# Expert ends normalised in one pass, and routers that read plainly normalised rows

## The edit

The gain and offset of the two norms ahead of the routers are moved into the routers' weights once, during the recurrent mixer: `w_route` is multiplied by the gain, and 16 small products add the offset's share to `b_route`. The routers then read rows that are only centred and divided by the deviation; VectorE makes the whole rows after them. At the end of the first expert layer the rows are normalised in one pass from PSUM, as the second layer already did; the gain and offset go into the turned tokens at once (ScalarE, and VectorE for the last quarter), and into the residual rows only after the short convolution. Gain and offset rows of six norms come by a DMA that writes all 128 partitions (two of 512 KB for each norm) in place of a 4 KB load and a broadcast on GpSimd. The first units of the short convolution are put in another order. In the S5 loop the product with the cosine moves from VectorE to GpSimd.

```diff
@@ SyncE @@
-                   (a["ln_g"][0, 1:2], 1), (a["ln_b"][0, 1:2], 1), (a["ln_g"][1, 1:2], 1), (a["ln_b"][1, 1:2], 1)]
+                   (a["ln_g"][0, 1:2], 1), (a["ln_b"][0, 1:2], 1), (a["ln_g"][1, 1:2], 1), (a["ln_b"][1, 1:2], 1),
+                   (a["ln_g"][0, 0:1], 1), (a["ln_b"][0, 0:1], 1), (a["ln_g"][1, 0:1], 1), (a["ln_b"][1, 0:1], 1)]
@@ GpSimd @@
+            def spread_rows(n, behind=None, count=2):
+
+                pool.wait_ge(*nth(behind or f"{ln_order[ln_order.index(n) - 1]}_normed", count))
+                for dst, src in zip((gain_bc, bias_bc), ln_rows[n]):
+                    pool.dma_start(dst, src.to_broadcast([P, D])).then_inc(S("rows_loaded"), 16)
...
             pool.wait_ge(*nth("down0", EXTRA + 1))
-            broadcast_rows("ffn0")
             load_s5()
...
             pool.wait_ge(*nth("sc_unit", SC_UNITS))
-            broadcast_rows("mix1")
+            spread_rows("ffn0", "mix0_normed", 3)
+            spread_rows("mix1", "ffn0_whole", 1)
             pool.wait_ge(*nth("down1", EXTRA + 1))
             broadcast_rows("ffn1")
...
+            spread_rows("s5")
...
+                nc.gpsimd.tensor_tensor(s5_q1[b], s5_h[b], s5_cos[:, 4 * g:4 * g + 4, :].unsqueeze(1).to_broadcast([P, 2, 4, NCH]), ALU.mult)\
+                    .then_inc(S("s5_q"), 1)
                 nc.gpsimd.tensor_tensor(s5_q2[b], s5_h[b], s5_turns_[:, 0:3:2, 4 * g:4 * g + 4, :], ALU.mult).then_inc(S("s5_q2"), 1)
...
-            broadcast_rows("mlp0")
-            broadcast_rows("mla")
+            spread_rows("mlp0")
+            spread_rows("mla")
@@ TensorE, the recurrent mixer's loop over its projections j @@
+                if j == 2:
+                    pe.wait_ge(*nth("route_loaded", 16 * 8))
+                    for l in range(2):
+                        for k in range(DC):
+                            mm = pe.matmul(ps[0:1, 1, 36 * l:36 * l + 36], par[:, k, 17 + 2 * l:18 + 2 * l], w_route[:, l, k, :],
+                                           start=(l == 0 and k == 0), stop=(k == DC - 1), skip_group_check=True)
+                    mm.then_inc(S("route_offset"), 1)
+                if j == 3:
+                    pe.wait_ge(*nth("route_scaled", 1))
                 if 2 <= j < 10:
                     lru_gates(j - 2)
@@ VectorE, the recurrent mixer's loop over its convolutions m @@
                 ins.then_inc(S("lru_conv"), 1)
                 dve.wait_ge(*nth("lru_conv", m + 1))
+                if m == 0:
+                    dve.wait_ge(*nth("route_offset", 1))
+                    V.tensor_tensor(b_route[0:1], b_route[0:1], ps[0:1, 1, 0:72].rearrange("p (l n) -> p l n", l=2), ALU.add)
+                    for l in range(2):
+                        ins = V.tensor_tensor(w_route[:, l], w_route[:, l], par[:, :, 16 + 2 * l].unsqueeze(2).to_broadcast([P, DC, NG + NE]),
+                                              ALU.mult)
+                    ins.then_inc(S("route_scaled"), 1)
@@ VectorE, mix_norm: the norms ahead of the routers @@
+                def whole_rows(i, b, m, scaled):
+
+                    if i == 0:
+                        dve.wait_ge(*(nth("rows_ready", 2) if n == "mix0" else nth("rows_loaded", 96)))
+                    dve.wait_ge(*nth(f"{n}_left", i + 1 + (b == 2)))
+                    link(V.tensor_tensor(hres[0:m, b, :], scaled, gain_bc[0:m, :], ALU.mult))
+                    V.tensor_tensor(hres[0:m, b, :], hres[0:m, b, :], bias_bc[0:m, :], ALU.add).then_inc(S(f"{n}_normed"), 1)
...
+                    V.tensor_scalar(scaled, x, mean_var[0:m, i, 0:1], mean_var[0:m, i, 3:4], ALU.subtract, ALU.mult)\
+                        .then_inc(S(f"{n}_left"), 1)
+                    whole_rows(i, b, m, scaled)
@@ VectorE, behind the short convolution @@
+            dve.wait_ge(*nth("rows_loaded", 64))
+            for b in (1, 2):
+                ins = V.tensor_tensor(hres[:, b, :], hres[:, b, :], gain_bc, ALU.mult)
+            link(ins)
+            for b in (1, 2):
+                ins = V.tensor_tensor(hres[:, b, :], hres[:, b, :], bias_bc, ALU.add)
+            ins.then_inc(S("ffn0_whole"), 1)
+            dve.wait_ge(*nth("ffn0_whole", 1))
             moe(1)
@@ VectorE, the end of the first expert layer @@
-                    V.scalar_tensor_tensor(out=x.rearrange("t (q n) -> t q n", q=4), in0=sums, scalar=mean_var[:, i, 0:1],
-                                           in1=gain_bc.rearrange("t (q n) -> t q n", q=4),
-                                           op0=ALU.subtract, op1=ALU.mult).then_inc(S("ffn0_taken"), 1)
...
+                    inverse_of(0)
+                    normed_half(0, 0, "ffn0_left")
+                    meta_deviations()
+                    normed_half(0, 1, "ffn0_normed")
...
@@ VectorE, the S5 loop @@
-                s5_by_cosine(g)
+            s5_last_turned(DC - 1)
```

More of the change, by code:

```diff
@@ L103, in first_and_second_block @@
         for kind in ("turned", "hT"):
-            share(kind, [(f"x_{kind}", 6)] + [(f"{n}_{kind}", 2 * len(b) - 2 * ((n, kind) == ("ffn1", "hT"))) for n, b in ln_blocks.items()])
+            share(kind, [(f"x_{kind}", 6)] + [(f"{n}_{kind}", 2 * len(b) - {"ffn0_hT": 1, "ffn1_hT": 2}.get(f"{n}_{kind}", 0)) for n, b in ln_blocks.items()])
         share("mixed", [(f"{n}_mixed", len(b)) for n, b in ln_blocks.items() if n.startswith("mix")])
@@ L133, in first_and_second_block @@
         share("meta_by_dve", [("meta_sum", 1), ("meta_square", 1), ("meta_normed", 1)])
-        share("left_normed", [(f"{n}_left", 1 + (n == "ffn1")) for n in ("mix0", "ffn0", "mix1", "ffn1", "mlp1")])
+        share("left_normed", [(f"{n}_left", {"mix0": 4, "mix1": 3, "mlp1": 1}.get(n, 2)) for n in ("mix0", "ffn0", "mix1", "ffn1", "mlp1")])
+        share("taken", [("ffn0_second", 1), ("second_hT", 2), ("s5_part", DC)])
+        share("by_pool", [("ffn1_whole", 2), ("s5_q2", DC - 1)])
         share("gated", [("lru_conv", 8), ("sc_joined", 12), ("s5_rotated", DC), ("glu_joined", GLU_UNITS)])
@@ L163, in first_and_second_block @@
         before = sb("before", [P, P])
-        par = sb("par", [P, DC, 16])
+        par = sb("par", [P, DC, 20])
         w_route = sb("w_route", [P, 2, DC, NG + NE])
@@ L471, in sc_factors, with turned_tokens @@
                     5: (t1, sc_s1), 6: (t2, sc_s2), 7: (t3, sc_s3)}[i]
+        def turned_tokens(m):
+            return ps[:, 6 + m // 4, P * (m % 4):P * (m % 4) + P]
         def turned_from(i, m):
@@ L479, in turned_to @@
             return hT[:, m, NMETA:T].rearrange("p (k c) -> p k c", k=CHUNK)[:, :, 32 * i:32 * i + 32]
+        scaled_rows = [work[:, 0:D], tmps[0], tmps[1]]
         xT = [region(DC * CAP * b, DC, CAP) for b in range(2)]
@@ L822, in _ @@
             nc.gpsimd.tensor_tensor(pool_pair[:, :], ones[:, 0:2], ones[:, 0:2], ALU.add)
[L824 to L838, removed]
+            pool.wait_ge(*nth("rows_ready", 4))
+            for i in range(2):
+                pool.wait_ge(*nth("ffn1_turned", 2 * i + 2))
+                link(nc.gpsimd.tensor_tensor(hres[:, i + 1, :], hres[:, i + 1, :], gain_bc, ALU.mult))
+                nc.gpsimd.tensor_tensor(hres[:, i + 1, :], hres[:, i + 1, :], bias_bc, ALU.add).then_inc(S("ffn1_whole"), 1)
+            pool.wait_ge(*nth("ffn1_whole", 2))
+            spread_rows("s5")
             def s5_by_sine(g):
@@ L868, in _ @@
                 nc.gpsimd.partition_broadcast(dst, dst[0:1, :], P).then_inc(S("attn_bc"), 1)
-            broadcast_rows("mlp1")
+            spread_rows("mlp1")
         @block.tensor
@@ L880, in transposes @@
                     if left:
-                        pe.wait_ge(*nth(left, i + 1 if n == "ffn1" else 1))
+                        pe.wait_ge(*nth(left, i + 1 if n.startswith("ffn") else 1))
                     elif hold:
@@ L1105, in moe, with turn_scaled @@
                 nb = len(blocks)
+                def turn_scaled(i):
+                    b = blocks[i]
+                    m = BLOCKS[b][1]
+                    for h in range(2):
+                        j = 2 * i + h
+                        pe.wait_ge(*nth(f"mix{l}_left", i + 1 + (h if b == 2 else 0)))
+                        if j >= 2:
+                            pe.wait_ge(*nth(f"mix{l}_hT", j - 1))
+                        for c in range(4):
+                            mm = pe.transpose(ps[:, j % 2, c * P:c * P + m], scaled_rows[b][0:m, (4 * h + c) * P:(4 * h + c + 1) * P],
+                                              ident[0:m, 0:m])
+                        mm.then_inc(S(f"mix{l}_turned"), 1)
                 def logits(i):
@@ L1119, in moe @@
                 if l == 0:
-                    pe.wait_ge(*nth("route_loaded", 16 * 8))
                     pe.wait_ge(*nth("consts", 6))
                 for i in range(nb):
-                    transposes(f"mix{l}", blocks, f"mix{l}_normed", only=i, left=f"mix{l}_left" if blocks[i] == 2 else None)
+                    turn_scaled(i)
                     if blocks[i] == 1:
```

(138 more changed lines are left out.)

70 lines of the change are left out of this document (16 added, 54 removed).

## What the kernel has to compute

```python
def layer_norm(x, g, b):
    y = (x - mean(x)) * rsqrt(var(x) + LN_EPS) * g + b

# first block
h = concatenate([meta, x])
h = layer_norm(ALPHA * h + rglru_mixer(h), ln_g[0, 0], ln_b[0, 0])       # "mix0"
h = layer_norm(ALPHA * h + hierarchical_moe(h), ln_g[0, 1], ln_b[0, 1])  # "ffn0"
h = layer_norm(ALPHA * h + shortconv_mixer(h), ln_g[1, 0], ln_b[1, 0])   # "mix1"
h = layer_norm(ALPHA * h + hierarchical_moe(h), ln_g[1, 1], ln_b[1, 1])  # "ffn1"
# hierarchical_moe: logits = h @ w_route + b_route choose a group of 8 experts and 2 of
# its experts for each token; each of the 32 experts: (silu(x @ w_gate) * (x @ w_up)) @ w_down

# second block
h = layer_norm(ALPHA * h + s5_mixer(h), ...)     # "s5": a diagonal complex recurrence, then a gated unit
h = layer_norm(ALPHA * h + sq_relu_mlp(h), ...)  # "mlp0"
h = layer_norm(ALPHA * h + mla_mixer(h), ...)    # "mla"
h = layer_norm(ALPHA * h + sq_relu_mlp(h), ...)  # "mlp1"
```

## Where the time went without the edit

| what | before |
|---|---|
| time, median of 3 | 1761.92 us |
| profiled execution, its own time | 1763.96 us |
| its span | 1762.0 us |
| PE busy | 1510.5 us (86%) |
| VectorE (DVE) busy | 931.6 us (53%) |
| GpSimd (POOL) busy | 100.2 us (6%) |
| DMA moved | 540.12 MB, mean 307 GB/s |
| chain that ended last | PE 56%, DMA 35%, DVE 5% |

### One profiled run, no edit

One profiled execution on the slowest core, in us unless ns is written; L12 is line 12 of the kernel. 1 busy time (PEld: TensorE's weight loads), 2 busy tenths in 40 slices (PEclk: granted clock), 3 DMA queues, 4 the chain that ended last, 5 costly groups with the idle time before them and its releaser, 6 DMA issues.

```text
span 1762.0 us, 33433 instructions
## 1 busy us (share of the span) xinstructions
PE 1510.5 (86%) x14947; PEld 1023.8 (58%) x14947; DVE 931.6 (53%) x1920; ACT 166.5 (9%) x393; POOL 100.2 (6%) x109
## 2 busy tenths in 40 slices
PE   8998968788767999896666666799999999999998
PEld 6755535454434896453333333489699446789843
DVE  6754334543234884334322212398977563897746
ACT  3310010000100101000100000121100002400000
POOL 2000100000000530000000000040000001000000
PEclk9999988888889999898888888899999999999999
DMA  9479999999999959999999999945454335345420
GB/s 310 185 321 415 393 413 426 426 426 426 427 426 417 385 207 366 413 424 428 427 427 427 427 427 427 416 155 205 157 192 176 141 114 183 128 146 190 157 82 24
DMA packets 80849, 540.12 MB, mean 307 GB/s; under 512 B 7456, under 2 KB 9568, under 8 KB 54336
## 3 DMA queue, kind: packets, MB, share of 16 engines
q1 hardware_dynamic: 78864, 531.19, 74.8%
q0 software_dynamic: 1808, 6.69, 1.0%
q10 hardware_dynamic: 32, 0.07, 0.0%
HBM read 531.63 MB, written 6.29 MB: 305 GB/s over the span
## 4 chain that ended last, share of the span: by engine, by line
PE 56%; DMA 35%; DVE 5%; issue 1%; SPq 1%; ACT 1%; POOL 0%; DVEq 0%; POOLq 0%; ACTq 0%
DMA ring<-in_moe_w_up 32%; PE ps L967 14%; PE ps L1572 11%; PE ps L991 9%; PE ps L1390 3%; DMA ring<-in_moe_w_down 3%; PE ps L903 3%; PE ps L1542 2%; PE ps L931 2%; PE ps L1651 1%; PE ps L999 1%; PE ps L1011 1%; PE ps L1032 1%; PE ps L946 1%; PE ps L1042 1%
## 5 line engine op out<-in xcount | busy, mean ns | idle before, releaser
L991 PE MATMUL ps<-ring,work 128*32 128x256 f32 x3584 | 298.7, 506 | 206.8 <-DMA ring<-in_moe_w_up 206.5
L991 PEld LDWEIGHTS ps<-ring,work 128*32 128x32 f32 x3584 | 163.1, 144 | 336.9 <-issue 309.0
L2231 DVE TENSOR_TENSOR rowb<-rowb,ps 128x128 f32<-128x128 f32 x64 | 18.4, 288 | 355.0 <-ACT rowb L1888 355.0
L967 PE MATMUL ps<-ring,work 128*128 128x512 f32 x312 | 139.5, 592 | 0.0
L1011 PE MATMUL ps<-ring,multi 128*32 128x256 f32 x1920 | 115.1, 379 | 1.4 <-DMA ring<-in_moe_w_down 1.3
L967 PEld LDWEIGHTS ps<-ring,work 128*128 128x128 f32 x312 | 59.0, 190 | 72.7 <-issue 72.7
L1572 PE MATMUL ps<-hT,ring 128*128 128x128 f32 x768 | 95.7, 275 | 0.7 <-ACT hT L1801 0.7
L967 PE MATMUL ps<-work 128*128 128x512 f32 x212 | 96.0, 592 | 0.0
L1572 PEld LDWEIGHTS ps<-hT,ring 128*128 128x128 f32 x768 | 90.6, 192 | 1.1 <-issue 1.1
L1011 PEld LDWEIGHTS ps<-ring,multi 128*32 128x32 f32 x1920 | 61.8, 110 | 43.3 <-DMA ring<-in_moe_w_down 2.2
L1032 PE MATMUL ps<-hres,rowb 128*32 128x256 f32 (+1 forms) x1240 | 84.5, 387 | 1.6 <-DVE rowb L2198 1.6
(11 more groups left out here) (633 smaller groups left out, 2244.6 us busy)
## 6 DMA issues: line engine op xcount, KB each, us to landing
ring<-in_moe_w_up SPq DMA_DIRECT2D x62, 2048.0 KB, 23.1
ring<-in_moe_w_gate SPq DMA_DIRECT2D x60, 2048.0 KB, 18.8
ring<-in_moe_w_down SPq DMA_DIRECT2D x58, 2048.0 KB, 24.0
ring<-in_w_ff SPq DMA_DIRECT2D x32, 2048.0 KB, 8.8
ring<-in_sc_w_in SPq DMA_DIRECT2D x6, 2048.0 KB, 23.2
ring<-in_ssm_w_glu SPq DMA_DIRECT2D x4, 2048.0 KB, 18.8
ring<-in_lru_w_in SPq DMA_DIRECT2D x3, 2048.0 KB, 17.5
ring<-in_lru_w_out SPq DMA_DIRECT2D x2, 2048.0 KB, 21.5
```

The source lines that it names most:

```text
L967: mm = pe.matmul(ps[:, product_bank[n][i], :], left[:, k, :], right[:, k, :], start=(j == 0 and k == 0), stop=(j == pieces - 1 and k == 1))
L991: mm = pe.matmul(ps[32 * q:32 * q + 32, bank, 0:256].rearrange("p (u n) -> p u n", u=2), x[:, k, :], gu[:, k, :, P * q:P * q + P], start=( ...
```

## Expected

TensorE was taken to bound the kernel before the first expert layer, then the expert weights' DMA. Terms 10.5 + 5 - 4.5 gave plus 11 us, so 1773 us, 8 times in 10 between 1765 and 1782.

## Measured

Slower: a run takes 1.5% more time than it did.

| what | before | after |
|---|---|---|
| time, median | 1761.55 us (4 runs, 1761.13 to 1763.7) | 1788.05 us (4 runs, 1786.55 to 1791.74) |
| ratio, with its 95% interval | | 1.015 (1.0138 to 1.0162) |
| profiled execution, its own time | 1763.96 us | 1787.18 us |
| its span | 1762.0 us | 1785.4 us |
| PE busy | 1510.5 us | 1510.6 us |

What follows compares the result with a forecast made beforehand.

Steps and rivals of the forecast that it cites:

- The early wait for the routers' weights: Recurrent mixer, after the third recurrent projection: TensorE waits for the routers' weights, second pair of gates at 38.4, plus 10.5 us.
- nothing gives the loss back: Stretch after the early wait: nothing later there has slack, so TensorE's early loss is kept to the end.
- The rows at the second router: Second router: two 1 MB spreads in turn with four passes between delay the second token block, plus 5 us.
- The gains: Three savings, at the first experts' end, in seven state groups and ahead of the gated unit: together minus 4.5 us.
- One pass less at the end of the first expert layer: Leaving the first experts takes one pass less, minus 1.5 us.
- The S5 loop with the cosine on GpSimd: Seven state groups: TensorE's 0.21 us wait in each goes, minus 1.5 us.
- no broadcast ahead of the gated unit: Ahead of the gated unit: no broadcast on GpSimd any more, minus 1.5 us.

## Review

### Why the prediction saw the direction and missed the size

The change made the kernel 26.5 us slower (1788.05 against 1761.55 us), where 1773 us had been forecast with a range of 1765 to 1782. The main cause is three waits of TensorE in a chain that runs almost without slack through all of them: for the routers' weights early on (12.1 us), for the gain and offset rows at the second router (11.8 us), and behind a branch (6.6 us). Undoing the three at once brought the time back to 1762.73 us, 1.0007 of the kernel before (0.9998 to 1.0017). In the two profiles these three, less 7.1 us by which other stretches were shorter, make 23.4 us; the other 3 us between the medians are not assigned to a place.

- **The early wait for the routers' weights: the mechanism right, the size near.** The forecast was 10.5 us later at the second pair of gates, from the last small load's issue plus its landing time, the products, the scaling and a convolution. It was 12.1 us (39.89 instead of 27.81): the weights had landed by 33.1 us, about as forecast, but the products took 2.1 instead of 1.4 us and VectorE's part behind them 2.5 instead of 1.2. With products and scaling moved to a place where the weights had long landed, the kernel took 1779.08 us, 9.0 us less. The forecast that nothing gives the loss back held. At the end of the first expert layer 9.8 of the 12.1 us were left, but the 2.3 us were not absorbed: from the first product into the residual rows to the layer's last sum the changed kernel took 487.6 us with the wait and 487.3 without it, and two profiles whose instructions do not differ up to there, the kernel before and the same with 56 idle instructions further on, took 489.9 and 487.6.
- **The rows at the second router: the mechanism right, the term mis-sized.** This is one of the two steps that failed. The forecast was plus 5 us: about 10 us for each of two loads, the landing time of 4 KB rows in a full stream, and, net of a shorter normalising, less than 2 us for the transfer of 2 MB. The pairs of 1 MB took 16.6 and 12.3 us, and the stretch from the end of the short convolution to the end of the second expert layer grew by 11.8 us (from +8.3 to +20.1). With 4 KB loads and a broadcast at the same place and in the same order the kernel took 1778.05 us, 10.0 us less, so the size of the loads was the cost. As the traces read, there is a deadline: TensorE ends the mixer's products 27.5 us after the loads can start, and VectorE must have used the rows by then; two small pairs make that (25.4 us), two pairs of 1 MB do not (35.6 us), and one 1 MB pair with the other moved into the first expert layer does (25.1 us; that kernel took 1780.99 us).
- **A pause of TensorE behind a branch: missing from the sum.** This is the other step that failed: the forecast had nothing here. At the end of the second expert layer TensorE stood still for 5.48 us behind the branch that skips further expert rounds, and its granted clock fell to 0.50, so that the next fourteen products took 5.37 instead of 3.66 us; from the last sum to the first turned tokens it took 12.47 instead of 5.84 us. TensorE runs the same products there as before; the change had put 56 more of its instructions ahead of the branch (21,848 instead of 21,792 in the traces). The kernel before, with 56 instructions that do nothing put ahead of that branch, paused for 5.51 us and took 1769.48 us, 7.84 us more; the changed kernel with 200 more lost the pause and took 1784.4 us, 3.65 us less. So the branch's place in the stream makes it, not the work and not the DMA load alone. What TensorE waits for there no run shows.
- The Trainium skill, Runtime: NRT & Kernel Launch, section Instruction fetch mechanics, says that a taken branch to a target outside the blocks at hand forces a DMA fetch before execution goes on. The traces fit that but do not show it: inside the pause a packet of 0.02 MB moved on an instruction queue, between 1157 and 1158 us, but in the kernel before one moved just as far behind the last sum (1137 to 1138 us), when TensorE had long gone on.
- **The gains: the sizes near, in part by luck.** One pass less at the end of the first expert layer was put at 1.5 us. The delay did shrink by 1.5 us there, from 9.8 to 8.3, but not through the pass: the short convolution's first product came 7.96 us behind the layer's last sum, before 7.85. The gain lies in the convolution's first products, which before ran at a granted clock of 0.50 (577 to 583 us) and after, behind ten filler products that were not there before, at 1.00. Nor is it steady: in four other changed kernels, where TensorE stood for 2.6 instead of 1.0 us at the layer's end, this stretch took 87.7 to 87.8 us, against 87.5 before and 85.9 after. The S5 loop with the cosine on GpSimd and no broadcast ahead of the gated unit were put at 1.5 us each. Behind the second expert layer the delay grew by 3.3 us, from 20.1 to 23.4, and 6.6 of it is the pause, so 3.3 us were gained: 1.5 at the gated unit, only 0.5 in the S5 loop, and 1.3 from six filler products that the changed kernel leaves out, which the forecast did not count. None of these was tried alone.

So the direction and two of three losses were read from the profile. The forecast failed by the term of the second router, 11.8 instead of 5 us because the transfer of the 1 MB pairs was put too low, and by a term that it did not have, the pause behind the branch, 6.6 us at its place.

### What to carry to other kernels

When a step is moved forward, compare the moment its inputs land with the moment the bounding engine gets there: 0.3 MB of small loads issued at 21 to 27 us and needed at 25 us cost 12.1 us, and 9.0 us came back when only their use was moved. A DMA that replicates rows to all partitions trades a 2.5 us broadcast on an idle engine for 1 MB in a stream that may be full, here 12 to 17 us for each pair. And where a kernel has a run-time branch, look behind it for a stretch that waits for nothing: a change elsewhere can move it, and a run padded with instructions that do nothing tells it from the change's own cost.

### What the runs showed of the hardware that was not expected

Fifty-six idle instructions in TensorE's stream added 7.84 us to an otherwise unchanged kernel (1769.48 against 1761.64 us): a pause of about 5.5 us behind a taken branch (5.24 to 5.59 us in the five kernels that had it), and a granted clock of 0.50 behind it. The first expert layer ends with the same kind of branch, and right behind that one TensorE stood for 0.54 us at most with nothing visible to wait for. At which places in the stream such a pause appears was not measured beyond the three tried.
